# Chunk gating rebuilt: gains folded into the columns, one scale per token, position mixing between the units, and separate accumulator banks where layers begin

**Profiler page.** One profiled execution on the slowest core, in us unless ns is written; L12 is line 12 of the kernel. 1 busy time (PEld: TensorE's weight loads), 2 busy tenths in 40 slices (PEclk: granted clock), 3 DMA queues, 4 the chain that ended last, 5 costly groups with the idle time before them and its releaser, 6 DMA issues.

```text
span 1979.5 us, 24435 instructions
## 1 busy us (share of the span) xinstructions
PE 1920.4 (97%) x9006; PEld 1575.7 (80%) x9006; DVE 1145.8 (58%) x1437; ACT 620.0 (31%) x842; POOL 168.9 (9%) x140
## 2 busy tenths in 40 slices
PE   6999999999999998999999999999999999999998
PEld 4878887778888886778888888878888777888886
DVE  5777867766766433686553254356666776424532
ACT  5223333343333222431322132223333343212221
POOL 2001001310000010241100000100000020000000
PEclk9989999999999999997999999999999999999999
DMA  4212222223332333221233343332222213332331
GB/s 140 75 54 86 86 76 63 86 87 105 95 95 95 106 104 121 84 86 53 99 95 97 98 137 95 97 95 77 68 76 75 65 49 117 98 99 91 97 100 68
DMA packets 55564, 177.63 MB, mean 90 GB/s; under 512 B 5891, under 2 KB 12179, under 8 KB 55356
## 3 DMA queue, kind: packets, MB, share of 16 engines
q1 hardware_dynamic: 46800, 168.32, 26.9%
q10 hardware_dynamic: 8684, 8.18, 1.6%
HBM read 173.26 MB, written 2.13 MB: 89 GB/s over the span
## 4 chain that ended last, share of the span: by engine, by line
PE 88%; DVE 7%; ACT 2%; issue 1%; DMA 1%; POOL 1%; ACTq 0%; DVEq 0%; SPq 0%; POOLq 0%
PE ps L464 28%; PE ps L465 27%; PE ps L466 27%; DVE wlo L1192 1%; PE ps L793 1%; PE ps L472 1%; PE ps L822 1%; PE ps L805 1%; DVE rbc L1203 1%; POOL ssum L1711 1%; DVE xlo L1198 0%; PE ps L823 0%; PE ps L553 0%; PE ps L664 0%; DMA lgb<-lngb 0%
## 5 line engine op out<-in xcount | busy, mean ns | idle before, releaser
L464 PE MATMUL ps<-xhi,whi 128*128 128x512 f32 x1576 | 631.7, 401 | 19.8 <-DVE wlo L1192 12.9
L466 PE MATMUL ps<-xlo,whi 128*128 128x512 f32 x1576 | 618.1, 392 | 0.0
L465 PE MATMUL ps<-xhi,wlo 128*128 128x512 f32 x1576 | 617.9, 392 | 0.0
L1192 DVE TENSOR_TENSOR wlo<-raw,whi 128x1024 fp32r<-128x1024 f32 x317 | 408.4, 1289 | 246.7 <-ACT whi L938 245.9
L938 ACT ACTIVATE whi<-raw 128x1024 fp32r<-128x1024 f32 x317 | 333.6, 1054 | 585.8 <-PE ps L466 507.7
L464 PEld LDWEIGHTS ps<-xhi,whi 128*128 128x128 f32 x1576 | 298.1, 189 | 94.4 <-issue 16.4
L466 PEld LDWEIGHTS ps<-xlo,whi 128*128 128x128 f32 x1576 | 298.1, 189 | 63.7
L465 PEld LDWEIGHTS ps<-xhi,wlo 128*128 128x128 f32 x1576 | 298.6, 189 | 59.6 <-issue 1.4
L464 PE MATMUL ps<-mh,whi 128*128 128x512 f32 x512 | 199.3, 389 | 0.0
L465 PE MATMUL ps<-mh,wlo 128*128 128x512 f32 x512 | 199.2, 389 | 0.0
L466 PE MATMUL ps<-mh,whi 128*128 128x512 f32 x512 | 199.2, 389 | 0.0
(11 more groups left out here) (295 smaller groups left out, 2108.7 us busy)
## 6 DMA issues: line engine op xcount, KB each, us to landing
raw<-wst SPq DMA_DIRECT2D x317, 512.0 KB, 3.5
h<-xT ACTq DMA_DIRECT2D x8, 256.0 KB, 6.3
out<-h SPq DMA_DIRECT2D x8, 256.0 KB, 2.1
oP<-oB ACTq DMA_DIRECT2D x16, 66.0 KB, 2.2
lgb<-lngb ACTq DMA_DIRECT2D x1, 1024.0 KB, 7.1
bias_a<-bias_rows ACTq DMA_DIRECT2D x4, 256.0 KB, 8.9
bias_b<-bias_rows ACTq DMA_DIRECT2D x4, 256.0 KB, 9.9
wsf<-wsT ACTq DMA_DIRECT2D x1, 512.0 KB, 3.5
```

The lines of the kernel that those rows point to most:

```text
L464: pe.matmul(o, w[0], x[0], start=first, stop=False, **kw)
L465: pe.matmul(o, w[1], x[0], start=False, stop=False, **kw)
L466: return pe.matmul(o, w[0], x[1], start=False, stop=done, **kw)
L1192: dve.tensor_tensor(wlo[:, n % SLOTS, :], raw[:, n % 2, :], whi[:, n % SLOTS, :].bitcast(F32), ALU.subtract).then_inc(s_split, 1)
```

**Old kernel.**

- median of 3 runs: 1981.37 us (1979.62 to 1981.46)
- the profiled execution: 1981.27 us, span 1979.5 us
- TensorE busy: 1920.4 us, 97% of the span
- VectorE, ScalarE, GpSimd busy: 1145.8, 620.0, 168.9 us
- mean granted clock of TensorE: 0.982 of full speed
- HBM read: 173.26 MB, 89 GB/s over the span

**Computes.**

```python
h = h + conv_ffn(rms_norm(h, norm_ffn_g), ...)
h = rms_norm(h, norm_final_g)                  # end of the first block
y = rms_norm(h, mix_norm_g)                    # second block, layer 0
uv = gelu(y @ w_in); u, v = split(uv)          # 1024 -> 2 x 1024
v = layer_norm(v, ln_g, ln_b)                  # over the 1024 columns of a token
w = tril(w_s)                                  # 8 groups of 128 x 128 positions
mixed = einsum('gts,bnsgc->bntgc', w, v) + b_s # in chunks of 128 tokens
h = h + (u * mixed) @ w_out
```

**Modification.**

- `ffout` to `cgv`: `xhi` and `xlo` are made from the unnormalised `h` times the product of both gains (`G_X1`) while `ffout` runs. Squares are taken twice, plain (`ssum`) and with a column factor (`ssum2`, factor `G_C1`, the root of the squared gain). After two units of `cgv`, `token_sums` makes the eight sums per 128 tokens as products with one column of ones; two square roots of 128x4 and one reciprocal of 128x8 follow; `spread` (behind the first half of `cgv`) turns them into banks 7 and 6 by eight products with the identity.
- The second half of `cgv` uses banks 0 to 3. `h` is normalised by DVE during that half, with bank 6 as the factor.
- The layer norm's gain and offset go into columns (`C_LNG`, `C_LNB`): the gain into the operation that empties the mixing banks, the offset, times the row sums of the masked position weights (two products `ones` x `wsf`), into the bias. POOL's eight passes and the `lgb` transfer go.
- `cgu` uses banks 6 and 7, and the mixing is cut into pieces of one or two groups behind its units 3 to 7 (`SPATIAL_BEHIND`). ACT makes the high half of v, DVE the low half.
- `wout` and `cgout` begin with `two_units`: six tiles of each of the first two units before the last two tiles of each. `wout` does so in banks 2 and 3.
- `ffin` and `up00` put their third unit in bank 3, `dil` its third in bank 4, without a wait for bank 0. The first turns of the loops are written out for that.
- `par` is widened to 224 numbers and the small tiles `eps`, `eps2`, `rtok`, `rtk` share one of 32, so that tiles start at multiples of 128 bytes.

```diff
-SQUARES = ["start", "wout", "ffout", "final1", "cgout", "down01", "dilout", "down11"]
+SQUARES = ["start", "wout", "ffout", "cgout", "down01", "dilout", "down11"]
-CG_BANKS = (2, 3, 4, 5), (6, 7, 2, 3)
+CG_BANKS = (2, 3, 4, 5), (0, 1, 2, 3)
+CGU_BANKS = (6, 7)
+SPATIAL_BEHIND = {3: (0,), 4: (1, 2), 5: (3, 4), 6: (5, 6), 7: (7,)}
+THIRD_BANK = 3
+DIL_BANK = 4
+OUT_BANKS = (2, 3)
-        par = sb("par", [P, NP])
+        par = sb("par", [P, 224])
-        eps = sb("eps", [P, 1])
-        rtok = sb("rtok", [P, NT])
+        few = sb("few", [P, 32])
+        eps, eps2, rtok, rtk = few[:, 0:1], few[:, 1:2], few[:, 4:8], few[:, 8:16]
...
+            def two_units(u, a, xs, early, own=None):
+                for ks in (range(early), range(early, UT)):
+                    for j in range(2):
+                        if ks[0] == 0:
+                            unit_ready(u + j)
+                            if own is None:
+                                acc_wait(a + j)
+                        for k in ks:
+                            ins = mm3(pe, bank(own[j] if own else (a + j) % 2), w_tile((u + j) % SLOTS, k), xs(k), k == 0, k == UT - 1)
...
-                    dense(u, a + 1, groups[1:], xs)
+                        dense(u, a + 1, groups[1:2], xs)
+                        dense(u, a + 2, groups[2:3], xs, banks=(THIRD_BANK,) * 2, free=True)
+                        dense(u, a + 3, groups[3:], xs)
...
-            norm("ffout")
+            def token_sums():
+                pe.wait_ge(s_ss, S0["ffout"] + 2 * KD)
+                for n, src in enumerate((ssum2, ssum)):
+                    for t in range(NT):
+                        ins = pe.matmul(bank(7)[:, NT * n + t:NT * n + t + 1], src[:, t * P:(t + 1) * P], ones[:, 0:1],
+                                        start=n == 0 and t == 0, stop=True, skip_group_check=True)
+                ins.then_inc(s_cts, 1)
+            def spread():
+                pe.wait_ge(s_ctk, 1)
+                for n in range(2):
+                    for t in range(NT):
+                        ins = pe.matmul(bank(7 - n)[:, t * P:(t + 1) * P], rtk[:, NT * n + t:NT * n + t + 1].to_broadcast([P, P]), ident,
+                                        start=t == 0, stop=True, skip_group_check=True)
+                ins.then_inc(s_csp, 1)
+            def positions_mixed(g):
+                if g == 0:
+                    pe.wait_ge(s_r, R0["ug"])
+                    pe.wait_ge(s_wsr, 1)
+                    pe.wait_ge(s_bs2, 1)
+                if g >= 4:
+                    pe.wait_ge(s_sgv, g - 3)
...
-            dense(U0["cgu"], A0["cgu"], full(8), x_tile)
+            for n in range(2):
+                ins = pe.matmul(bank(4 + n), ones, wsf[:, 4 * n:4 * n + 4, :], start=True, stop=True)
+            ins.then_inc(s_wsm, 1)
+            pe.wait_ge(s_h2, KD)
+            for m in range(KD):
+                dense(U0["cgu"] + m, A0["cgu"] + m, full(1), x_tile, banks=CGU_BANKS)
+                for g in SPATIAL_BEHIND.get(m, ()):
+                    positions_mixed(g)
...
+            layer_norm(0)
+            layer_norm(1)
+            u_rows(0)
+            lo(U0["cgu"] + 1)
+            v_lo(0)
+            layer_norm(2)
+            v_lo(1)
+            layer_norm(3)
+            u_rows(1)
+            lo(U0["cgu"] + 2)
+            v_lo(2)
+            v_lo(3)
...
-            for t in range(NT):
-                v = vt[:, t, :]
-                pool.wait_ge(s_lnd, t + 1)
-                chain(pool.tensor_tensor(v, v, lgb[:, 0, :], ALU.mult))
-                pool.tensor_tensor(v, v, lgb[:, 1, :], ALU.add).then_inc(s_lng, 1)
```

More of the change, by code:

```diff
@@ L541, in loop @@
                     dense(u, a + done, groups[done:], xs, free=True)
+                elif early:
+                    two_units(u, a, fresh(xs, made, count), early, own)
+                    if own:
+                        pe.wait_ge(s_free, a)
+                    dense(u, a + 2, groups[2:], xs, free=own is not None)
                 else:
@@ new lines, in _ @@
+            hi(U0["cgv"] + 1)
+            act.wait_ge(s_cts, 1)
+            for n, e in enumerate((eps2, eps)):
+                act.activation(rtk[:, NT * n:NT * n + NT], bank(7)[:, NT * n:NT * n + NT], ACT.Sqrt, bias=e[:, 0:1], scale=1.0 / D).then_inc(s_ctr, 1)
+            hi(U0["cgv"] + 2)
+            hi(U0["cgv"] + 3)
+            act.wait_ge(s_ctk, 1)
+            for f in range(2):
+                if f:
+                    for j in range(4, 8):
+                        hi(U0["cgv"] + j)
@@ L1072, in _ @@
                 act.wait_ge(s_unit, U0["cgv"] + 4 * f + 4)
                 for t in range(NT):
[L1074 to L1078, removed]
+                    act.activation(vt[:, t, f * T:(f + 1) * T], bank(CG_BANKS[f][t]), ACT.Gelu, scale=rtk[:, t:t + 1]).then_inc(s_cac, 1)
@@ L1079, in _ @@
+            v_hi(1)
+            hi(U0["cgu"] + 1)
+            v_hi(2)
+            v_hi(3)
+            for m in range(2, KD):
+                u_gelu(m - 2)
                 hi(U0["cgu"] + m)
-                act.wait_ge(s_free, A0["cgu"] + m + 1)
-                act.activation(uf[:, m, :], uf[:, m, :], ACT.Gelu).then_inc(s_cac, 1)
+            u_gelu(KD - 2)
+            u_gelu(KD - 1)
             residual("cgout", 2, 4, 4, G_MLP2, "cgout")
@@ new lines, in _ @@
+            for m in range(2):
+                hidden_tile(m)
+            with dve.Fori(1, KF // 2, 1) as i:
+                chain.loop(i, 2 * 4, 1)
+                for m in range(2):
+                    hidden_tile(m, i)
+                chain.end(KF // 2)
+            dve.wait_ge(s_gnc, 1)
+            residual("ffout", 2, 12, 4, G_X1)
+            lo(U0["cgv"])
+            lo(U0["cgv"] + 1)
+            dve.wait_ge(s_ctr, 2)
+            dve.reciprocal(rtk[:, :], rtk[:, :]).then_inc(s_ctk, 1)
@@ L1491, in layer_norm @@
+            lo(U0["cgu"])
+            dve.wait_ge(s_cld, 32)
+            dve.wait_ge(s_wsm, 1)
+            for g in range(KD):
+                ins = dve.scalar_tensor_tensor(bsb[:, g, :], bank(4 + g // 4)[:, g % 4 * P:(g % 4 + 1) * P], par[:, C_LNB + g:C_LNB + g + 1],
+                                               bsb[:, g, :], ALU.mult, ALU.add)
+            ins.then_inc(s_bs2, 1)
+            dve.wait_ge(s_lns, 1)
+            chain(dve.reciprocal(mv[:, :, 3], mv[:, :, 2]))
             def layer_norm(t):
-                dve.wait_ge(s_cac, 8 + t + 1)
@@ L1568, in out_of_bank @@
                 if j == 2:
-                    rows(u, a, dvf[:, :])
+                    rows(u, a, dvf[:, :], b=DIL_BANK if k == 2 else None)
                     return
```

299 lines of the change are left out of this document (168 added, 131 removed).

**Effect.** New time over old: 0.9817, so faster.

The changed kernel takes 1943.17 us (median of 4 runs, 1942.03 to 1946.15), the kernel before 1981.09 beside it. The ratio is 0.9817, 95% interval 0.9804 to 0.9831; it is estimated from the runs and is not the quotient of the two medians, 0.9809. The forecast was 1947.0 with a range of 1942 to 1955. The profiled execution took 1946.15 us with a span of 1944.4.

The account below looks back on a forecast made before the run. TensorE, busy 97% of the span, bounds the kernel through idle time, low clock and number of products. Gains of 26.7 (`ffout` to `up00`), 4.7 (`wout`) and 2.75 (third units), 34.2 us, took 1981.27 to 1947.0; range 1942 to 1955.

Parts of the forecast that it names:

- the fall of the clock: Between `ffout` and `up00`: one drop to the lower clock level behind a thin place, costing 1.7 us.
- The new wait: TensorE waits at the first mixing piece, behind unit 3 of `cgu`, for v's low halves: 2.0 us, between none and 5.
- The token sums, the spread and the weight sums: Short TensorE products between `ffout` and `cgout`: 2.1, 2.3 and 2.0 us, taken as 5.3 together, between 4 and 6.4.
- the chain of DVE: DVE's work from `cgv`'s last product to v's last low half, ahead of the first mixing piece: 25.4 us.
- The aggregate: First link of DVE's chain after `cgv`: ends 4.8 us after the last product of `cgv`, as before.
- The bias operations: Eight 128x128 operations out of PSUM in DVE's chain: 0.29 us each, 2.3 in all; 5.5 at the upper price.
- all three thin places: One-column sums, spread and the wait before the mixing: places where the clock might fall; one fall put into the sum.
- The single price: Every fall of the clock costs what `wout` showed, 1.6 to 1.7 us.
- The low half of y: At `wout`: the last one comes at 379.6, leaving 0.2 to 0.3 us of waiting; gain there 4.7 us.
- Third units: Waits of 0.95, 0.83 and 0.97 us at three third units go: gain 2.75 us, or nothing.
- the second rival: Third-unit waits only move to the fourth unit: +2.75 us, 1949.8; chance 0.06.
- The third rival: Tile position sets the products' pace: 0.2133 us against 0.2264 for 512 columns, 100 us, 1848; chance 0.02.

Follow-up runs that it names:

- `one_block`: The changed kernel with all eight mixing pieces behind unit 7 of `cgu`, in one block again; 1946.7 us, ratio 0.9828.
- `unit_sooner`: The changed kernel with the first mixing piece behind unit 2 of `cgu` in place of unit 3, the others spread; 1951.41 us, ratio 0.9855.
- `cgout_plain`: The changed kernel with `cgout` begun unit by unit, as before, in place of six tiles of each of two units; 1942.13 us, ratio 0.9808.

**Why the prediction was right, point by point.**

**What bounds the kernel.** Right. TensorE's idle time and its low clock were the gain; the stage shows both gone.

**`ffout` to `cgout`.** The mechanism was right, the sum 3.3 us too long: 150.7 with the fall of the clock, 147.4 measured. Two terms carry it. The new wait was 0.3 us and not 2.0, and no fall came, which was put at 1.7. The token sums, the spread and the weight sums take 1.7 us each from start to start (785.58 to 787.29, 798.27 to 799.97, and 821.85 to 823.81 less one distance), 5.1 against 5.3. The step that was mis-sized in the wait is the chain of DVE: its end came 23.7 us after the last product of `cgv`, not 25.4. The aggregate was 0.6 us sooner (826.17 - 822.02 = 4.15 against 4.8), and the rest is in the main a sum of durations where starts were wanted: a `wlo` of 1.23 us at 833.29 is followed at 834.43, after 1.14. For TensorE the prediction read distances from starts, for DVE it did not. The bias operations, a form without a row, were 0.27 each, near the 0.29 taken from the nearest row.

**The clock.** One fall was put into the sum, none and three were the ends; none came, at all three thin places, so the sum's 1.7 was not needed and its size is not tested there. `one_block` and `unit_sooner` bear out half of what stood behind the estimate: without a wait ahead of them short products keep the clock at 1.00, and behind a wait it falls and comes back. The single price does not hold: a fall cost 1.6 to 1.7 us where only products of 512 columns followed (`wout`), 3.2 in `unit_sooner`, and before the change the 96 short products took 8.9 us more behind theirs (20.11 against 11.2). So the pieces between the units may also limit what a fall costs; one run each speaks for it. The Trainium skill's page "TensorE: Matmul & The Clock Gate", section "A second HAM failure mode: psum-queue depth-cycling", warns of idle times between groups that go round the banks; the units and pieces between 845.5 and 878.7 us go round six banks at a clock of 1.00. TensorE was busy for 32.90 of those 33.20 us, so the idle times that the page speaks of didn't arise; this trace neither shows the effect nor refutes it.

**`wout` and the third units.** 4.6 us in the trace against 4.7; alone it measured 4.1. The low half of y for which 0.3 us of waiting were to stay is in time. Third units: 2.65 us alone against 2.75, and the second rival, a wait at the fourth unit, did not come.

**Tiles at multiples of 128 bytes.** The value, zero, was right, the reason was not whole. The prediction compared only with the kernel before, where the operands of TensorE behind the small tiles lay at such multiples already: `par` took 704 bytes there, `eps` and `rtok` 32 each, 768 together (174 numbers, and sizes go in steps of 32 bytes). It did not ask where they would lie behind the new, larger `par` without the padding: there they cost 15.5 us, two fifths of the gain. The third rival (the position sets the product's pace) had the mechanism right and the starting point wrong: 0.227 is the pace in place, 0.2335 the one off place.

**The sum.** Span against span the profiled execution gained 35.1 us, where the sum says 34.2: 3.3 more in the stage, 2.4 less elsewhere. There stand a fall of the clock behind `up10`'s wait, which the kernel before did not have (from the wait's end on, the 288 products up to `down10` take 67.02 us, 1602.90 to 1669.92, in place of 65.41, 1640.60 to 1706.01), and a longer end at the low clock (1.0 us). The other runs of the changed kernel, 1942.03 to 1943.83, lie 2 to 4 us below the profiled one, which leaves the median 3.8 under the forecast, near the lower end of the range. That the profiled execution came within 0.9 us of the forecast was luck: the 3.3 us by which the stage was put too long were offset by 2.4 us lost where the sum has no term.

**What to carry to other kernels.**

Price a wait as its length and the low clock behind it, and the low clock by the products that stand there: 1.6 us or so where all had 512 columns, 8.9 where 96 short ones came first. When a chain on any engine is counted, add the distances from start to start, not the durations. After every change of tile sizes look at where the operands of TensorE start: a tile added far ahead of them can slow each product by 3% without a wait anywhere in the profile. An edit that is made at two places for one reason is to be priced at each: `two_units` was worth 4 us at `wout`, with banks of its own, and nothing at `cgout`.

**What was not expected of the hardware.**

The distance between products of 512 columns depends on where the moving operand starts: 0.2266 us at a multiple of 128 bytes, 0.2335 at 32, 64 and 96 bytes behind one, and 0.229 where only the weights' tiles lie 64 bytes off.

Equal waits did not have equal ends. At the same place of `up10`, in the kernel before and in the changed one, first before:

```profile
1640.60 0.50 PE L464 MATMUL ps<-xhi,whi 128*128 128x512 f32 x1 [2.03 <-DVE mr L1527]
1640.94 0.40 PE L465 MATMUL ps<-xhi,wlo 128*128 128x512 f32 x1
```

```profile
1602.90 0.61 PE L487 MATMUL ps<-xhi,whi 128*128 128x512 f32 x1 [2.04 <-DVE mr L1667]
1603.30 0.63 PE L488 MATMUL ps<-xhi,wlo 128*128 128x512 f32 x1
```

2.03 us left the clock at 1.00, 2.04 us brought it to 0.50, with the same work on both sides: the second product takes 0.40 us in the one and 0.63 in the other. Whether the clock falls can't be read from the length of one wait of some 2 us. Executions of one kernel differ by up to 4 us, and such falls are likely part of it: `cgout_plain`, with the same stage, took 1942.13 us in its profiled execution at a mean clock of 0.993, the changed kernel 1946.15 at 0.989. That they are all of it is not shown.
